# Layer norm factor as a power on GpSimd instead of a square root on ScalarE and a reciprocal on VectorE

### Which function is being tuned?

```python
def layer_norm(x, g, b):
    xf = x.astype(jnp.float32)
    mu = jnp.mean(xf, axis=-1, keepdims=True)
    var = jnp.mean(jnp.square(xf - mu), axis=-1, keepdims=True)
    y = (xf - mu) * lax.rsqrt(var + LN_EPS) * g.astype(jnp.float32) + b.astype(jnp.float32)
    return y.astype(x.dtype)

def swiglu_ffn(h, w_gate, w_up, w_down):
    return (jax.nn.silu(h @ w_gate) * (h @ w_up)) @ w_down

def hybrid_mixer(h, ...):
    q, k, v, g, glu_a, glu_b, gate_r, gate_c = jnp.split(h @ w_in + b_in, SPLIT_POINTS, axis=-1)
    q = rotary(q, cos, sin) * RET_DK ** -0.5
    k = rotary(k, cos, sin)
    r = retention_chunkwise(q, k, v)
    r = group_norm_of_each_head(r) * ret_gn_g
    ret_out = (jax.nn.silu(g) * r) @ w_ret_o
    u = depthwise_causal_conv(glu_a * jax.nn.sigmoid(glu_b), conv_k) + conv_b
    conv_out = jax.nn.silu(layer_norm(u, conv_ln_g, conv_ln_b)) @ w_conv_o
    return (jax.nn.sigmoid(gate_r) * ret_out + jax.nn.sigmoid(gate_c) * conv_out) @ w_out

def reference(x, ...):
    x = layer_norm(alpha * x + 0.5 * swiglu_ffn(x, ffn1...), ln1_g, ln1_b)
    m = hybrid_mixer(x, ...)
    x = layer_norm(alpha * x + m, ln2_g, ln2_b)
    x = layer_norm(alpha * x + 0.5 * swiglu_ffn(x, ffn2...), ln3_g, ln3_b)
    return x
```

### Which lines change?

The matrix of ones holds 1/1024, so the two sums leave TensorE as means, and the scale in the three instructions that read them is dropped. The epsilon is added where the variance is made. The square root on ScalarE and the reciprocal on VectorE are gone; in their place GpSimd raises the variance to the power -0.5, 128x512, at the step where the reciprocal stood. The semaphore between square root and reciprocal is gone with them.

```diff
--- before.py
+++ after.py
...
@@ -779,12 +779,8 @@
                     e.wait_ge(s_stat.s, s_stat[ln, 7])
                     if ln_no[ln] > 0:
                         e.wait_ge(s_mul.s, s_mul[lns[ln_no[ln] - 1], 3])
-                    s_msq.up(e.activation(out=msq[:], in_=ps[:, 6, :], func=AF.Square, scale=1.0 / D), ln)
-                    s_mean.up(e.activation(out=mean[:], in_=ps[:, 6, :], func=AF.Copy, scale=1.0 / D), ln)
-
-                def ls2(ln):
-                    e.wait_ge(s_var.s, s_var[ln])
-                    s_std.up(e.activation(out=var[:], in_=var[:], func=AF.Sqrt, bias=cvc("eps")), ln)
+                    s_msq.up(e.activation(out=msq[:], in_=ps[:, 6, :], func=AF.Square), ln)
+                    s_mean.up(e.activation(out=mean[:], in_=ps[:, 6, :], func=AF.Copy), ln)
 
                 def lno(ln, kc):
                     kind, t = ln
@@ -891,8 +887,6 @@
                         dn(*a)
                     elif kind == "ls1":
                         ls1(*a)
-                    elif kind == "ls2":
-                        ls2(*a)
                     elif kind == "lno":
                         lno(*a)
                     elif kind == "glu":
@@ -964,8 +958,8 @@
                     e.wait_ge(s_msq.s, s_msq[ln])
                     if ln_no[ln] > 0:
                         e.wait_ge(s_rstd.s, s_rstd[lns[ln_no[ln] - 1]])
-                    s_var.up(e.scalar_tensor_tensor(out=var[:], in0=ps[:, 7, :], scalar=1.0 / D, in1=msq[:],
-                                                    op0=ALU.mult, op1=ALU.subtract), ln)
+                    s_var.up(e.scalar_tensor_tensor(out=var[:], in0=ps[:, 7, :], scalar=EPS, in1=msq[:],
+                                                    op0=ALU.add, op1=ALU.subtract), ln)
 
                 def lsub(ln, j):
                     v = resid(ln)[:, 2 * j:2 * j + 2, :]
@@ -974,10 +968,6 @@
                         e.wait_ge(s_ysq.s, s_ysq[ln, 7])
                         e.wait_ge(s_yad.s, s_yad[ln, 7])
                     s_sub.up(e.tensor_tensor(out=v, in0=v, in1=mean[:].unsqueeze(1).to_broadcast([P, 2, TT]), op=ALU.subtract), (ln, j))
-
-                def ls2(ln):
-                    e.wait_ge(s_std.s, s_std[ln])
-                    s_rstd.up(e.reciprocal(out=rstd[:], in_=var[:]), ln)
 
                 def lmul(ln, j):
                     v = resid(ln)[:, 2 * j:2 * j + 2, :]
@@ -1190,6 +1178,11 @@
                     s_yad.up(e.tensor_tensor(out=ysb[:] if kc == 7 else ysum[:], in0=R[:, 0, :] if kc == 1 else ysum[:],
                                              in1=R[:, kc, :], op=ALU.add), (ln, kc))
 
+                def ls2(ln):
+
+                    e.wait_ge(s_var.s, s_var[ln])
+                    s_rstd.up(e.tensor_tensor(out=rstd[:], in0=var[:], in1=half[:, 0:1].to_broadcast([P, TT]), op=ALU.pow), ln)
+
                 def lno(ln, kc):
                     kind, t = ln
                     if kind == "c":
@@ -1224,7 +1217,7 @@
                 s_init.up(e.memset(zcol, 0.0), "zcol")
                 s_init.up(e.memset(half[:], -0.5), "half")
                 e.memset(cv[:, CV["eps"]:CV["eps"] + 1], EPS)
-                s_init.up(e.memset(ones[:], 1.0), "ones")
+                s_init.up(e.memset(ones[:], 1.0 / D), "ones")
                 e.wait_ge(d_cv.s, 16)
                 e.tensor_scalar(out=cv[:, CV["A"]:CV["A"] + 32], in0=cv[:, CV["ln1_g"]:CV["ln1_g"] + 32],
                                 scalar1=ALPHA, scalar2=None, op0=ALU.mult)
@@ -1255,6 +1248,8 @@
                         merge(*a)
                     elif kind == "st":
                         yadd(*a)
+                    elif kind == "ls2":
+                        ls2(*a)
                     elif kind == "lno":
                         lno(*a)
                     if kind == "dn" and a == (("1", 1), 0):
```

More of the change, by code:

```diff
@@ L329, in build_program @@
 def build_program():
-    names = ("grp aev dev stat yad ysq sqa mean msq var std rstd sub mul lno lnf qadd kadd scb kzb st sz sbf bn ve mvs rs nmr gate mrg "
+    names = ("grp aev dev stat yad ysq sqa mean msq var rstd sub mul lno lnf qadd kadd scb kzb st sz sbf bn ve mvs rs nmr gate mrg "
              "init cva un bvs").split()
@@ L446, in _emit @@
             s.begin(nc, es)
-        (s_grp, s_aev, s_dev, s_stat, s_yad, s_ysq, s_sqa, s_mean, s_msq, s_var, s_std, s_rstd, s_sub, s_mul, s_lno, s_lnf, s_qadd, s_kadd,
+        (s_grp, s_aev, s_dev, s_stat, s_yad, s_ysq, s_sqa, s_mean, s_msq, s_var, s_rstd, s_sub, s_mul, s_lno, s_lnf, s_qadd, s_kadd,
          s_scb, s_kzb, s_st, s_sz, s_sbf, s_bn, s_ve, s_mvs, s_rs, s_nmr, s_gate, s_mrg, s_init, s_cva, s_un, s_bvs) = sems.values()
```

### What did one profiled run look like?

One profiled execution on the slowest core, in us unless ns is written; L12 is line 12 of the kernel. 1 busy time (PEld: TensorE's weight loads), 2 busy tenths in 40 slices (PEclk: granted clock), 3 DMA queues, 4 the chain that ended last, 5 costly groups with the idle time before them and its releaser, 6 DMA issues.

```text
span 3881.2 us, 59545 instructions; the slowest of 8 cores (3865.9 to 3881.2 us)
## 1 busy us (share of the span) xinstructions
PE 3676.9 (95%) x19156; PEld 1718.2 (44%) x19520; DVE 1884.6 (49%) x3008; ACT 1168.7 (30%) x1852; POOL 982.1 (25%) x927
## 2 busy tenths in 40 slices
PE   7997999889998999999999999999999999999996
PEld 3443444434443444444444444444444444444442
DVE  1124312656445654654665456456545654664432
ACT  1112311333243333332432333233324323332211
POOL 1014201432233123213312321232133124212222
PEclk9998999999999999999999999999999999999998
DMA  9689945898889858555745775584567457654552
GB/s 185 121 158 186 211 108 125 197 229 185 211 244 209 197 205 253 146 185 202 220 131 184 234 191 174 188 234 133 188 212 209 148 180 232 171 179 166 197 180 76
DMA packets 218156, 716.40 MB, mean 185 GB/s; under 512 B 24752, under 2 KB 66096, under 8 KB 211248
## 3 DMA queue, kind: packets, MB, share of 16 engines
q1 hardware_dynamic: 193056, 572.50, 48.0%
q0 software_dynamic: 22496, 123.29, 16.6%
q10 hardware_dynamic: 2304, 16.78, 1.3%
HBM read 696.68 MB, written 139.53 MB: 215 GB/s over the span
## 4 chain that ended last, share of the span: by engine, by line
PE 83%; DMA 4%; DVE 4%; issue 4%; POOL 2%; ACT 2%; SPq 1%; DVEq 0%; ACTq 0%; POOLq 0%
PE ps L534 59%; PE ps L565 13%; PE ps L620 4%; PE ps L599 3%; DMA U<-xT 2%; DMA U<-wbf 1%; ACT U L863 1%; POOL rs L1163 1%; DVE U L986 1%; PE ps L672 1%; PE ps L710 1%; PE ps L648 1%; DMA U<-udram 1%; DVE st L1057 1%; DVE nmr L1066 1%
## 5 line engine op out<-in xcount | busy, mean ns | idle before, releaser
L534 PE MATMUL ps<-U 128*128 128x512 bf16 x11369 | 2550.1, 380 | 71.4 <-DMA U<-wall 16.4
L534 PEld LDWEIGHTS ps<-U 128*128 128x128 bf16 x11648 | 1133.8, 98 | 1408.4 <-issue 100.2
L943 DVE SCALAR_TENSOR_TENSOR U<-sgt,ps 128x512 bf16<-128x512 f32 x352 | 241.8, 687 | 802.1 <-PE ps L534 715.9
L565 PE MATMUL ps<-U 128*128 128x512 bf16 x2756 | 621.9, 383 | 5.5 <-DVE U L943 2.3
L758 ACT ACTIVATE U<-ps,cv 128x512 f32<-128x512 f32 (+1 forms) x448 | 304.0, 686 | 717.2 <-PE ps L534 326.6
L758 ACT ACTIVATE sgt<-ps 128x512 f32<-128x512 f32 x352 | 210.2, 597 | 722.8 <-PE ps L534 708.3
L565 PEld LDWEIGHTS ps<-U 128*128 128x128 bf16 x2816 | 276.5, 99 | 333.0 <-issue 15.9
L1156 POOL TENSOR_TENSOR U<-U 128x512 bf16<-128x512 f32 x128 | 176.8, 1381 | 864.6 <-DVE U L1008 864.4
L766 ACT ACTIVATE ysq<-U 128x512 bf16<-128x512 f32 x256 | 160.0, 630 | 669.4 <-DVE U L960 243.1
L1190 POOL TENSOR_TENSOR ysum<-ysum,U 128x512 f32<-128x512 f32 x160 | 225.6, 1410 | 217.3 <-DVE U L960 104.9
L1204 POOL TENSOR_SCALAR U<-U,cv 128x512 f32<-128x512 f32 x192 | 192.4, 1007 | 267.8 <-ACT U L813 226.4
(11 more groups left out here) (79 smaller groups left out, 2288.3 us busy)
## 6 DMA issues: line engine op xcount, KB each, us to landing
U<-wbf SPq DMA_DIRECT2D x811, 512.0 KB, 4.4
wbf<-wall POOLq DMA_DIRECT2D x89, 512.0 KB, 10.1
U<-udram SPq DMA_DIRECT2D x256, 135.0 KB, 5.6
hr<-U POOLq DMA_DIRECT2D x60, 512.0 KB, 11.7
U<-hr SPq DMA_DIRECT2D x60, 512.0 KB, 7.2
U<-wall POOLq DMA_DIRECT2D x33, 512.0 KB, 17.1
wbf<-U SPq DMA_DIRECT2D x33, 512.0 KB, 21.6
U<-xT SPq DMA_DIRECT2D x32, 512.0 KB, 18.6
```

The costliest lines, as they stand in the source:

```text
L534: inst = e.matmul(ps[:, b, :], lhsT=w[:, k, :], rhs=src[:, k, :], start=(k == 0), stop=(k == n - 1))
L565: mm = e.matmul(ps[:, b, :], lhsT=ring[:, slot_of[g], r * P:(r + 1) * P], rhs=act[:, fc, :], start=(fc == 0), stop=(fc == NFC - 1))
L943: s_un.up(e.scalar_tensor_tensor(out=act[:, fc, :], in0=sgt[:, n % NSG, :], scalar=0.5, in1=bank(name), op0=ALU.mult, op1=ALU.mult), (f, fc))
```

### How long did it take before?

| | before |
|---|---|
| median of 3 runs | 3888.43 us (3882.27 to 4012.73) |
| profiled execution | 3882.73 us |
| its span (slowest core) | 3881.2 us, cores 3865.9 to 3881.2 us |
| granted TensorE clock, by core | 0.983 to 0.987 |
| TensorE matmul busy | 3676.9 us, 95% |
| VectorE busy | 1884.6 us, 49% |
| ScalarE busy | 1168.7 us, 30% |
| GpSimd busy | 982.1 us, 25% |
| chain that ended last | PE 83%, DMA 4%, DVE 4%, issue 4%, POOL 2%, ACT 2% |

### Faster or slower?

The edit cost 56.8% of the run time.

| | before | after |
|---|---|---|
| profiled execution | 3882.73 us | 6093.69 us |
| its span (slowest core) | 3881.2 us | 6092.1 us |
| GpSimd busy | 982.1 us, 25% | 3617.5 us, 59% |
| VectorE busy | 1884.6 us, 49% | 1804.5 us, 30% |
| ScalarE busy | 1168.7 us, 30% | 1064.7 us, 17% |

The time after is 6097.09 us at the median; the ratio to before is 1.568, with a 95% interval of 1.565 to 1.572. The kernel became 57% slower. (In some executions the cores of one die run at a lower granted clock and finish later; these are left out of the ratio and of every comparison.)

The account below looks back on a forecast made before the run. TensorE, busy 95% of the span, was taken as the bound. 3881 + 2160 (main phase) + 200 (first phase) + 105 (tail) - 20 (gain) gave about 6300 us, taken as 6200 us for missed overlap; range 3855 to 6600 us.

Parts of the forecast that it names:

- price by the column: GpSimd's 128x512 power: 160 ns fixed plus 215 ns for each column, so 110 us each and 3500 us for 32.
- start-up: Other reading of the 4-column powers: their 860 ns are nearly all fixed cost, so 512 columns take 3 to 8 us.
- fixed orders: GpSimd works in fixed order, so rotary adds, merges, row sums and small retention powers stand behind each long power.
- What is hidden: Main phase: TensorE has some 10 to 30 us of work before needing GpSimd; about 90 us stall a norm.
- Which order stops TensorE: GpSimd's order was claimed: its rotary adds, merges, row sums and small powers wait behind each power, stalling TensorE.
- The first phase: Early part of the kernel: four norms stalling about 50 us each, 200 us in all.
- 24 norms of the main phase: Tiles where three norms follow each other: about 90 us of stall for each norm, 2160 us in all.
- The tail: Last norm at the kernel's end: 105 us added.
- overlap: Allowance for overlap that the forecast had missed, lowering its time from about 6300 us to 6200 us.
- The gain of the removed root, table loads and reciprocals: At 32 norms on ScalarE and VectorE: at most some 20 us, as those engines mostly wait for TensorE.
- The rival: GpSimd's 512-column power takes 3 to 8 us, hidden under four subtractions; about 3870 us; within 2% given 0.40.

### Why was the prediction right, and which of its terms were mis-sized?

**The main cause.** The kernel takes 57% more time (6097 us; 1.568 of before) because a power over 128x512 on GpSimd takes 82 us, 32 times, and each of them adds some 69 us to the time. With an add in place of the power, and all the rest as changed (the factor is then no usable one), the kernel took 3847.45 us, 0.9915 of before. So the power's duration is the whole of the loss.

**The price by the column.** The forecast took the only powers in the trace before, 4 columns in 1018 ns, and asked whether this is a start-up or a price by the column. It chose the column, took 160 ns as the start and got 215 ns a column, 110 us in all. The choice was right, but it was a choice: the forecast said itself that the 4-column rows can't rule the start-up out, gave a time near that of before a chance of 0.40, and stated a range, 3855 to 6600 us, that held both cases. That the result lies in this range says little; what was borne out is the reading with the price by the column and the fixed orders behind it. The size was too high by a third: powers of 4, 256 and 512 columns took 1.02, 41.1 and 81.9 us, which is 159.3 ns a column and 0.38 us for the start. No row gave the 160 ns: the nearest was an instruction of another kind, a multiply of 24 columns in 274 ns. Had 0.38 us been taken, the 4 columns alone would have given (1.018 - 0.38) / 4 = 160 ns. With four columns an error of 0.2 us in the start is magnified 128 times.

**What is hidden.** The forecast credited TensorE with 10 to 30 us of work before it would need GpSimd, and so 90 of 110 us of stop for each norm of the main phase. Measured, a tile with three norms went from 351.0 to 556.1 us, 68.4 us a norm, and to 437.2 us, 28.7 us a norm, where only half of the columns were raised to the power. The hidden part is 13 to 14 us either way. As far as two lengths can show, it belongs to the place in the order of steps and not to the length of the instruction.

**Which order stops TensorE.** The forecast named GpSimd's: rotary adds, merging adds and small powers stand behind the long one. That mechanism is real and enough: with the root and the reciprocal in place and a spare power that nothing reads, the kernel took 6025.81 us. But it is one of two. In the changed kernel VectorE waits 2351.7 us at its multiplies for the factor, with the evacuations of banks behind it; of TensorE's waits 966 us (523.2, 200.5, 121.4 and 121.1) end with work of VectorE and 1045 us with ScalarE's. And where the factor was made late on VectorE (25 reciprocals in place of one, GpSimd free) the kernel took 6487.58 us. The two holds overlap and don't add. From these two runs I conclude, without a run of either, that moving the power's neighbours off GpSimd would not have saved the kernel, nor would moving the multiplies later.

**The first phase was the term that was sized too small.** The forecast gave four norms 50 us each there, and with 24 norms of the main phase and the last one it counted 29 of the 32. In fact no norm is spared. TensorE's sum for the first norm and for the seventh, the first behind this phase, before and after the change:

```profile
304.32 0.38 PE L576 MATMUL ps<-ysb,ones 128*128 128x512 bf16 x1
...
879.14 0.38 PE L576 MATMUL ps<-ysb,ones 128*128 128x512 bf16 x1
```
```profile
304.02 0.38 PE L576 MATMUL ps<-ysb,ones 128*128 128x512 bf16 x1
...
1299.57 0.38 PE L576 MATMUL ps<-ysb,ones 128*128 128x512 bf16 x1
```

That is 574.8 us before and 995.6 us after, 421 us more for six norms, 70 us each. The 25 norms from there to the last one's sum (3845.75 us before, 5981.64 us after) cost 1716 us, 68.6 us each. Up to 1130 us of the changed kernel TensorE stops behind VectorE's evacuations of gate and down projections, 69.2, 121.4 and 121.1 us in total, a hold that the forecast had not counted. The tail was sized 105 us by the price of 110: from the last norm's variance (3847.8 and 5983.5 us) to the end 33.4 us passed before and 108.6 us after, 75 us more.

**The sum came out close in part by luck, because errors offset each other.** 6200 us was forecast, against 6097 us. The stops of the 24 norms were taken 518 us too long in all (2160 against 24 x 68.4 = 1642 us) and the tail 30 us; the six norms of the first phase were taken 221 us too small, and one more norm, some 70 us, was left out. The terms add up to 6326 us; the last 126 us were taken off for overlap without a row that shows it. The gain of the removed root, table loads and reciprocals, forecast as at most 20 us, is 35 us (3882.12 to 3847.45 us).

**The rival.** That a power is nearly all start-up, and 512 columns cost 3 to 8 us, would have given about 3870 us. It is refuted by the straight line through three lengths. The run with an add shows that the rival's consequence was read rightly: a short instruction at that place (1.5 us) costs nothing, and the kernel gains 0.85%. That the price hangs on the values is not borne out either: a spare power that read the root of the variance in place of the variance took 81.9 us at the median, against 82.0 us.

### What carries over to other kernels?

An instruction seen only at a tiny size has two unknowns, the start and the price by the column; before it is used 128 times as wide, time one wide instance, or carry both readings through the forecast, since here they were 110 us and 3 to 8 us, and 82 us was measured. On engines that work through a fixed order, the cost of a long instruction is its length less what the others can do before they need that engine or its result (here 13 us of 82), and it is paid at each use. Count every engine that stands at the result, not only the one that executes: here either of two was enough to stop TensorE.

### What did the runs show of the hardware?

A power on GpSimd costs 159.3 ns a column of 128 partitions in f32, where the add of the same operands in the same place took 1484 ns for 512 columns, 2.9 ns a column: 55 times as much. The duration did not change with the values: 512 columns took 82.0 us of the variance and 81.9 us of its root, at the median. The Trainium skill's GPSIMD Engine Reference, section "Elementwise — side-by-side cycle accounting", gives 4497 ns for an f32 add over 2048 columns; an estimate from it, by the column, is 1.1 us for 512, and this case's adds at 1277 to 1484 ns are somewhat above that.

After a stop of 67 us TensorE's first matmuls go at half speed, at the lower of its two levels, 1.2 GHz: the granted clock is 0.50 for 5 us and then 1.00 (2.4 GHz). The stretches of the changed kernel (us, busy us of each engine with its instructions, granted clock, share of DMA, GB/s):

```profile
2221.00:2226.00 5.00, 4.95 (x12) 1.75 (x13) 5.00 (x7) 1.18 (x2) 0.04 (x1) 0.50 0.01 3
2226.00:2236.00 10.00, 10.00 (x48) 4.51 (x47) 1.73 (x3) 4.07 (x6) 6.74 (x8) 1.00 0.68 231
```

The 12 take 5.18 us, 432 ns each, where the chain of the kernel before has 49 in 10.74 us, 219 ns each, in a dense stretch. The Trainium skill's "TensorE: Matmul & The Clock Gate", section "Wait — 56ns, not 53.3ns?", gives 426.7 ns between matmuls of 512 columns at 1.2 GHz and 215.7 ns at 2.4 GHz; the trace agrees, with 432 and 219 ns. The half speed comes to 12 x 213 ns, some 2.5 us a stop, and doesn't carry the loss.
